# Mixer steps in another order, late constants on another queue, VectorE's low parts in the gating layer, and a merged final norm

## The diff under test

It moves steps in the mixer's list (latent norm and VectorE's gate step earlier, rotary key step later, key sums and key scaling earlier, two steps of the linear attention heads ahead of the convolution taps). Four loads of constants go from ScalarE's queue to SyncE's, behind the first four granules. In the gating layer all low halves of u0 and u1 go from GpSimd to VectorE, GpSimd takes up its low halves with go0, and the spatial product stands ahead of u1 and no longer inside it. The final norm is done inside the last feed-forward layer, by half tiles, with ScalarE and VectorE each scaling and storing one half.

```diff
         put("cq", 1, "uturn", 0)
-        put("u1", 0, "cnorm", second=True)
+        put("ckvg", 3, "gate0")
+        put("u1", 0, "cnorm")
         put("u1", 1, "gate1")
-        put("u1", 1, "krope", second=True)
         put("u1", 2, "cturn")
         put("u1", 3, "gate1b")
+        put("uq0", 1, "krope", second=True)
         put("uq0", 1, "uturn", 1)
         put("q", 0, "gate2")
         put("q", 0, "qss", 0, second=True)
         put("q", 2, "gate3")
         put("ukv0", 0, "qss", 1, second=True)
         put("k", 0, "qrope", second=True)
-        put("v", 0, "kss", second=True)
-        put("v", 2, "kmul")
+        put("ukv1", 0, "kss")
+        put("v", 1, "kmul")
...
             put("o", 1, "m1b", h, 6 * h, second=True)
-            put("o", 1, "m4b", h, 6 * h + 4, second=True)
+            put("o", 1, "m4b", h, 6 * h + 4)
...
-            turned_last = [(w + "b", v) for w, v in first_parts[g] if w in ("c5", "m5")]
+            steps += [("m5b", v) for w, v in first_parts[g] if w == "m5"]
+            turned_last = [("c5b", v) for w, v in first_parts[g] if w == "c5"]
...
                 st.load(sp, g)
+                if g == LOOK - 1:
+                    first = P + 8
+                    sp.dma_start(m.consts[:, first:], I["c_consts"][:, first:]).then_inc(rows_in, 16)
+                    sp.dma_start(m.rows[:, :], I["v_rows"]).then_inc(rows_in, 16)
+                    sp.dma_start(sel[:, :, :], I["c_sel"]).then_inc(rows_in, 16)
+                    sp.dma_start(m.wr[:, :, :], I["w_router"][0].rearrange("(k p) n -> p k n", p=P)).then_inc(m.wr_in, 16)
...
-            act.dma_start(m.consts[:, first:], I["c_consts"][:, first:]).then_inc(rows_in, 16)
-            act.dma_start(m.rows[:, :], I["v_rows"]).then_inc(rows_in, 16)
-            act.dma_start(sel[:, :, :], I["c_sel"]).then_inc(rows_in, 16)
-            act.dma_start(m.wr[:, :, :], I["w_router"][0].rearrange("(k p) n -> p k n", p=P)).then_inc(m.wr_in, 16)
...
-                elif what == "gate1":
+                elif what == "gate0":
                     dve.wait_ge(*evac_at["ckvg"][1])
                     dve.wait_ge(gates_ready, 1)
...
-        dense(name, I["a_w_in_2"][0], n0, by_dve=(0, 4) if name[0] == "v" else ())
+        dense(name, I["a_w_in_2"][0], n0, by_dve=(0, 4))
...
-            for i, name in enumerate(order + ["go0", "go1"]):
-                for g in at[name] if i else []:
-                    if g + look <= last + 1:
-                        st.split_lo(pool, g + look)
-                if name == "v1":
-                    pool.wait_ge(var_ready, 1)
-                    pool.tensor_scalar(bvar[:, :], bmv[:, :, 1], EPS, None, ALU.add).then_inc(rs_ready, 1)
-                    pool.wait_ge(rs_ready, 1)
-                    pool.tensor_tensor(brs[:, :], bvar[:, :], m.half[:, 0:T], ALU.pow).then_inc(rs_ready, 1)
+            pool.wait_ge(var_ready, 1)
+            pool.tensor_scalar(bvar[:, :], bmv[:, :, 1], EPS, None, ALU.add).then_inc(rs_ready, 1)
+            pool.wait_ge(rs_ready, 1)
+            pool.tensor_tensor(brs[:, :], bvar[:, :], m.half[:, 0:T], ALU.pow).then_inc(rs_ready, 1)
+            for g in range(at["go0"][0], last + 2):
+                st.split_lo(pool, g)
...
+            def spatial():
+                pe.wait_ge(v_ready, T)
+                pe.wait_ge(wsp_ready, 1)
+                for q in range(G_GROUPS):
+                    mm = pe.matmul(ps[:, 4 + q // 2, (q % 2) * SEQ:(q % 2 + 1) * SEQ], wsp[:, q, :],
+                                   vt[:, :, q * P:(q + 1) * P], start=True, stop=True)
+                    if q % 2:
+                        mm.then_inc(sp_ps, 1)
...
                 if i >= 2:
                     pe.wait_ge(z_act, T * (i - 1))
+                if name == "u1":
+                    spatial()
...
-                    if name == "u1" and j == 0:
-                        pe.wait_ge(v_ready, T)
...
+                if i == 0:
+                    for g in at["u0"]:
+                        st.split_lo(dve, g)
             link(ins)
             for t in range(T):
                 ins = dve.bn_aggr(bmv[:, t, :], bst[:, t, :, :].rearrange("p i s -> p (i s)"))
             ins.then_inc(var_ready, 1)
+            st.split_lo(dve, at["u1"][0])
             dve.wait_ge(rs_ready, 2)
             for t in range(T):
                 dve.tensor_scalar(vt[:, t, :], vt[:, t, :], bmv[:, t, 0:1], brs[:, t:t + 1], ALU.subtract,
                                   ALU.mult).then_inc(v_ready, 1)
+            st.split_lo(dve, at["u1"][1])
...
+                sp.dma_start(gain_row[:, :], I["final_norm_2"].partition_broadcast(P)).then_inc(gain_in, 16)
+                for t in range(T):
+                    sp.wait_ge(y_dve, t + 1)
+                    sp.dma_start(dram[:, t, 0:BANK], y[:, t, 0:BANK]).then_inc(m.out_done, 16)
+                sp.wait_ge(m.out_done, 32 * T)
...
-                act.wait_ge(x_ready, T)
-                norm_act(act, m, use + 1, range(1))
+                for t in range(T):
+                    for h in range(2):
+                        act.wait_ge(x_ready, 2 * t + h + 1)
+                        act.activation(m.xs[:, t, h * BANK:(h + 1) * BANK], m.x[:, t, h * BANK:(h + 1) * BANK], ACT.Square,
+                                       scale=float(D) ** -0.5, accum_out=halves[:, t, h:h + 1]).then_inc(half_sum, 1)
+                    act.wait_ge(scaled, 2 * t + 2)
+                    act.wait_ge(end_ready, t + 1)
+                    act.activation(y[:, t, BANK:], y[:, t, BANK:], ACT.Copy, scale=ends[:, t, 1:2]).then_inc(y_act, 1)
+                    act.wait_ge(y_act, t + 1)
+                    act.dma_start(dram[:, t, BANK:], y[:, t, BANK:]).then_inc(m.out_done, 16)
...
-                norm_pool_tile(pool, m, use + 1, 0)
+                for t in range(T):
+                    pool.wait_ge(half_sum, 2 * t + 1)
+                    pool.tensor_scalar(halves[:, t, 0:1], halves[:, t, 0:1], EPS, None, ALU.add).then_inc(first_done, 1)
+                    pool.wait_ge(mean_done, t + 1)
+                    pool.tensor_tensor(ends[:, t, 1:2], ends[:, t, 0:1], m.half[:, 0:1], ALU.pow).then_inc(end_ready, 1)
...
+                    if final:
+                        if t == 0 and h == 0:
+                            dve.wait_ge(gain_in, 16)
+                        dve.wait_ge(x_ready, 2 * t + h + 1)
+                        dve.tensor_tensor(y[:, t, h * BANK:(h + 1) * BANK], dst, gain_row[:, h * BANK:(h + 1) * BANK],
+                                          ALU.mult).then_inc(scaled, 1)
+                        if h == 1:
+                            dve.wait_ge(first_done, t + 1)
+                            dve.wait_ge(half_sum, 2 * t + 2)
+                            dve.tensor_tensor(ends[:, t, 0:1], halves[:, t, 0:1], halves[:, t, 1:2], ALU.add).then_inc(mean_done, 1)
+                        if t == 1:
+                            dve.wait_ge(scaled, 2 * h + 1)
+                            dve.wait_ge(end_ready, h + 1)
+                            dve.tensor_scalar(y[:, h, 0:BANK], y[:, h, 0:BANK], ends[:, h, 1:2], None, ALU.mult).then_inc(y_dve, 1)
...
-def final_norm(nc, m, I, out, use):
...
-        swiglu(nc, m, I, st, at, 1, 5, final=True)
-        final_norm(nc, m, I, out, 6)
+        swiglu(nc, m, I, st, at, 1, 5, out)
```

More of the change, by code:

```diff
@@ L1931, in _, with swiglu @@
                 add_to_x(dve, m, st, at, f"go{h}", [4 + 2 * h + t for t in range(T)], h)
-def swiglu(nc, m, I, st, at, l, use, final=False):
+def swiglu(nc, m, I, st, at, l, use, out=None):
     with ExitStack() as ctx:
@@ L1953, in swiglu @@
                              "sums_ready", "x_ready"))
+        final = out is not None
+        if final:
+            gain_row, gain_in = sb("gain_row", [P, D]), sem("gain_in")
+            y, halves, ends = sb("y", [P, T, D]), sb("halves", [P, T, 2]), sb("ends", [P, T, 2])
+            half_sum, scaled, first_done, mean_done, end_ready, y_act, y_dve = (
+                sem(s) for s in ("half_sum", "scaled", "first_done", "mean_done", "end_ready", "y_act", "y_dve"))
+            dram = out[0].rearrange("(t p) d -> p t d", p=P)
         g0 = at[f"ffn{l}"]
@@ L2035, in _ @@
             if final:
-                sp.dma_start(m.final_gain[:, :], I["final_norm_2"].partition_broadcast(P)).then_inc(m.gain_in, 16)
+                sp.dma_start(gain_row[:, :], I["final_norm_2"].partition_broadcast(P)).then_inc(gain_in, 16)
[3 more added lines that the diff above has]
+                sp.wait_ge(m.out_done, 32 * T)
         @block.scalar
@@ L2558, in program @@
         diff_attention(nc, m, I, st, at, 4)
-        m.final_gain, m.gain_in = sb("final_gain", [P, D]), sem("final_gain_in")
-        swiglu(nc, m, I, st, at, 1, 5, final=True)
-        final_norm(nc, m, I, out, 6)
+        swiglu(nc, m, I, st, at, 1, 5, out)
 _INS = ["x", "w_in", "w_a_out", "w_b_out", "w_uq", "w_ukv", "w_c_out", "w_out", "w_router", "w_e_gate", "w_e_up",
```

## The computation

```python
x = x + mixer(x)              # three branches: gated linear attention, convolution, latent attention
x = x + expert_choice_ffn(x)  # 16 experts, each takes its top 32 tokens
# second block: gmlp_mixer, swiglu, diff_attention, swiglu
u, v = split(gelu(rms_norm(x) @ w_in)); v = layer_norm_gain(v, v_gain)
z = einsum('gts,bcsgd->bctgd', w_sp * causal, v) + b_sp
x = x + (u * z) @ w_out
...
c_q, c_kv = latent parts of rms_norm(x) @ w_in            # in the mixer
qh = rms_norm(c_q) @ w_uq ; kv = rms_norm(c_kv) @ w_ukv
qh, kh = rope_tail(rms_norm(qh)), rope_tail(rms_norm([k_nope, k_r]))
...
return rms_norm(x, final_norm)
```

## The kernel as it stood

| quantity | before |
|---|---|
| time, median of 3 runs | 1555.95 us (1554.91 to 1558.05) |
| profiled execution, its own time | 1553.9 us |
| its span | 1552.1 us |
| TensorE busy | 1343.7 us (87%) |
| VectorE, ScalarE, GpSimd busy | 518.9, 482.3, 216.6 us |
| mean granted TensorE clock | 0.937 |
| low half of a granule 128x2048, VectorE | 2331 ns |
| the same on GpSimd | 4648 ns |
| DMA rate, mean, and in the expert stage | 288 GB/s, about 432 GB/s |

### Profiler output for the unedited kernel

The page is one execution under the profiler, slowest core; times in us unless marked ns, Lnnn a source line. Parts: engine busy times, 40 slices in busy tenths (PEclk is TensorE's granted clock), DMA queues, the critical chain, the costliest instruction groups (busy, mean ns, idle before and its releaser), DMA issues. The chain is left out here.

```text
span 1552.1 us, 17920 instructions
## 1 busy us (share of the span) xinstructions
PE 1343.7 (87%) x7120; PEld 853.9 (55%) x7120; DVE 518.9 (33%) x878; ACT 482.3 (31%) x737; POOL 216.6 (14%) x132
## 2 busy tenths in 40 slices
PE   7999999998777776667776777999999999999998
PEld 7778878633222221222222222877888777788886
DVE  5897768310000000000000000645333436653333
ACT  6656564310000000000000000635444467564442
POOL 0010000000000000000000000761322171113221
PEclk9999999999888888888889888999999999999999
DMA  7564437999999999999999999845555454265640
GB/s 247 171 183 117 115 128 290 388 423 431 430 432 432 434 429 433 430 429 432 432 431 433 433 429 421 311 144 187 193 181 197 145 201 138 96 213 169 202 161 28
DMA packets 117793, 446.83 MB, mean 288 GB/s; under 512 B 8552, under 2 KB 61160, under 8 KB 98544
## 3 DMA queue, kind: packets, MB, share of 16 engines
q1 hardware_dynamic: 116112, 445.29, 74.0%
q10 hardware_dynamic: 1632, 0.88, 0.2%
HBM read 445.10 MB, written 1.05 MB: 287 GB/s over the span
## 5 line engine op out<-in xcount | busy, mean ns | idle before, releaser
L1488 PE MATMUL ps<-sb_ring,sb_consts 128*32 128x384 f32 x1776 | 193.9, 595 | 82.9 <-DMA sb_ring<-w_e_up 45.7
L170 PE MATMUL ps<-net_whi,sb_xhi 128*128 128x512 f32 x480 | 190.6, 397 | 1.5 <-DVE sb_xlo L2433 1.0
L172 PE MATMUL ps<-net_whi,sb_xlo 128*128 128x512 f32 x480 | 187.6, 391 | 0.0
L171 PE MATMUL ps<-net_wlo,sb_xhi 128*128 128x512 f32 x480 | 187.5, 391 | 0.0
L1509 PE MATMUL ps<-sb_e_ring,sb_hT 128*32 128x512 f32 x540 | 180.7, 649 | 2.3 <-DMA sb_e_ring<-w_e_down 2.2
L1488 PEld LDWEIGHTS ps<-sb_ring,sb_consts 128*32 128x32 f32 x1776 | 63.3, 130 | 213.6 <-issue 108.9
L1509 PE MATMUL ps<-sb_mid,sb_hT 128*32 128x512 f32 x180 | 107.0, 758 | 55.9 <-DMA sb_e_ring<-w_e_down 55.1
L1978 ACT ACTIVATE net_whi<-sb_ring 128x2048 fp32r<-128x2048 f32 x64 | 122.1, 1916 | 58.4 <-PE ps L172 55.4
L1589 DVE TENSOR_TENSOR sb_sg<-ps,sb_sg 128x384 f32<-128x384 f32 x16 | 8.9, 558 | 358.5 <-PE ps L1488 358.5
L1991 DVE TENSOR_TENSOR net_wlo<-sb_ring,net_whi 128x2048 fp32r<-128x2048 f32 x46 | 107.1, 2331 | 58.2 <-ACT net_whi L1978 58.2
L1991 POOL TENSOR_TENSOR net_wlo<-sb_ring,net_whi 128x2048 fp32r<-128x2048 f32 x18 | 83.7, 4648 | 215.7 <-ACT net_whi L1978 215.7
(11 more groups left out here) (368 smaller groups left out, 1947.6 us busy)
## 6 DMA issues: line engine op xcount, KB each, us to landing
sb_ring<-w_e_gate SPq DMA_DIRECT2D x28, 3072.0 KB, 39.1
sb_e_ring<-w_e_down SPq DMA_DIRECT2D x46, 1536.0 KB, 35.2
sb_ring<-ffn_w_gu SPq DMA_DIRECT2D x88, 512.0 KB, 4.5
sb_ring<-w_e_up SPq DMA_DIRECT2D x14, 3072.0 KB, 38.9
sb_ring<-w_e_up SPq DMA_DIRECT2D x20, 1536.0 KB, 40.7
sb_mid<-w_e_up SPq DMA_DIRECT2D x16, 1536.0 KB, 42.0
sb_mid<-w_e_down SPq DMA_DIRECT2D x15, 1536.0 KB, 32.4
sb_ring<-ffn_w_down SPq DMA_DIRECT2D x22, 1024.0 KB, 4.8
```

The costliest lines, as they stand in the source:

```text
L170: pe.matmul(out, hi, whi, start=start, stop=False)
L171: pe.matmul(out, hi, wlo, start=False, stop=False)
L172: return pe.matmul(out, lo, whi, start=False, stop=stop)
L1488: mm = pe.matmul(ps[j * CAP:(j + 1) * CAP, GATE if i < 4 else UP, 0:FJ], xgs[:, k, :], rows[:, q * E_FF + j * FJ:q * E_FF + (j + 1) * FJ], ...
```

## Measured

Run time went down by 1.1%.

The changed kernel takes 1539.26 us (median of 3 runs, 1538.22 to 1540.79) against 1555.95 us before, a ratio of 0.9893 with a 95% interval of 0.9879 to 0.9907. It is 16.7 us faster. Its profiled execution has a span of 1536.4 us, 15.7 us less than that of before.

What follows compares the result with a forecast made beforehand. TensorE was taken to bound the kernel on both sides of the expert stage, the weights' DMA inside it. Mixer 8, gating layer 3.5 and end 2 us sum to 13.5, less 1 us: 1543.5 us, range 1539 to 1549.

Steps and rivals of the forecast that it cites:

- the mixer: Ahead of the expert stage: TensorE's two waits, the lower clock and small waits go, 8 us gained in all.
- the gating layer: Normalisations of v shrink from 10.13 to about 2 us with GpSimd quiet, TensorE's 1.99 us wait goes; 3.5 us gained.
- the end: Final norm after the last sum: half-size squares, scalings and stores on two queues should save 2 us.
- 1 us was taken off: Whole kernel: deduction of 1 us from the summed gain of 13.5 us for waits that reappear.
- The wait at the latent product: Mixer: TensorE's 2.5 us wait for the latent turn's low part goes, with 1.7 us lost to lower clock behind it.
- The wait at the first attention turns: Mixer: TensorE's 2.5 us wait for the scaled keys is covered by key scaling a granule earlier.
- Small waits in the heads and the start: Mixer: small waits in the heads and a start with less in front of the weights, put at 1.5 us.
- its weight stream follows the mixer: Expert stage, bounded by the weights' DMA: a mixer that ends earlier moves everything behind it.
- pays for VectorE's new work: Gating layer: quicker normalisations pay for VectorE's four low halves of 2.3 us each and the earlier spatial product.
- The way to a slower kernel: DMA stream swallows the mixer's gain, normalisations keep 10 us: near 1561 us; chance of slower by over 0.2%: 0.04.

## Looking back

### Why the prediction was right

I forecast 1543.5 us (1539 to 1549) and the kernel took 1539.26 us: the direction and the main mechanism hold, the gain was put 4.2 us too low, and the time lies just inside the range; one of its three runs, 1538.22 us, lies outside. The terms erred both ways. In the profiled executions the mixer gave 10.1 us for 8 forecast, the gating layer 4.0 us for 3.5, the end 0.6 us for 2, and the expert stage 1.0 us where 1 us was taken off; that the sum comes so near is in part luck.

**The main cause** is the new order of the mixer's steps. Put into the kernel before by itself, it took 1545.66 us against 1556.06 us, 10.4 of the 16.7 us. TensorE bounds this part, and the small steps of the other engines came too late for it in three places.

**The wait at the latent product (2.5 us, with 1.7 us of lower clock).** Forecast as gone, and gone. I put it down to the latent norm and the gate step being a granule late. With the gate step alone put back the whole 2.5 us returned (1543.27 us): ScalarE stood 4.15 us for a VectorE step of 0.16 us and had a table load of 1.28 us behind it, ahead of the latent high parts. With all latent steps back the kernel took 1543.69 us, no more in any measurable way. So the gate step has to be early; whether moving it alone would have been enough was not tried.

**The wait at the first attention turns (2.5 us).** Forecast as covered; 0.4 us is left. With the key sums and the key scaling put back the wait was 2.5 us again and the stage 2.1 us longer. The whole kernel then took 1544.01 us, 4.8 us above the changed one; the other 2.7 us are not explained. Its profiled execution, the longest of four, spent 3.7 us more in the expert stage.

**Small waits in the heads and the start, put at 1.5 us, were the mis-sized term.** They came to 4.2 us. Of this 2.6 us lie between the first attention turns and the convolution's turn, where TensorE had waited four times, 2.0 us in all, for VectorE's scaled rows and low parts of a head, which stood behind convolution taps or a weight's low half in its list. The other 1.6 us lie ahead of the latent turn. There 0.5 us is a wait for the latent norm that is gone, and about 1 us is the late constants: the first weight product starts at 11.9 and 12.2 us in the two profiles with them on ScalarE's queue and at 10.9 to 11.3 us in the six with them behind the weights on SyncE's. That the heads' moves made the 2.6 us was read from the traces; no run took them or the constants' move away alone.

**The expert stage passes the gain on.** I said that its weight stream follows the mixer. It starts 10.1 us earlier and takes 671.7 us against 672.7 us; over all eight profiles its length lies between 670.7 and 675.4 us, with no tie to how early it starts. The 1 us taken off for waits that reappear was not needed.

**The gating layer, put at 3.5 us, gave 4.0 us.** The reason was right: with GpSimd making low halves at the same time, each normalisation of v takes 5.1 us, without it 0.77 us. That the time saved there pays for VectorE's new work does not add up in my own numbers (8.1 us saved, 9.2 us for four low halves); there was room because VectorE had idle time, 7.4 us in one piece ahead of its second statistics of v in the kernel before. The two moves of this layer depend on each other. The stage took 76.6 us with neither and 72.6 us with both. With all else changed, the low parts' move alone gave 74.5 us (1541.68 us for the whole kernel) and the earlier spatial product alone 78.5 us (1545.54 us). By itself the earlier product is a cost, as I had booked it, 1.9 us here, because TensorE then waits 4.1 us for the slow normalisations; once these are quick it gives 1.9 us. Where it is missing, TensorE waits 1.5 us for the mixed u: VectorE's four mixing instructions take 5.70 us beside GpSimd's low halves, against 1.68 us undisturbed. They take 6.02 us in the changed kernel too, but end 2.8 us ahead of their reader there. The Trainium skill, "SBUF — State Buffer", section "Who interferes with whom", says that VectorE and GpSimd share one pair of ports, that whichever instruction starts first holds it to its end, and that VectorE needs it for a tensor_scalar in a fast mode or, beside a GpSimd instruction that reads SBUF, for two inputs in SBUF. The traces agree: 5.1 us for an instruction of 0.77 us beside GpSimd instructions of 4.8 us.

**The end, put at 2 us, gave 0.5 us** from the start of TensorE's last product to the end of the span (7.8 to 7.3 us). I counted the halved pieces and not the order of the lists. From the last sum on, the smaller pieces save 1.2 us, but that sum comes 0.7 us later behind the product, because VectorE first works on half tiles that were ready earlier. ScalarE scales and issues the first tile's store ahead of squaring the third half, 1.3 us after its sum was there; this holds the last square back by about 0.2 us more. No run took the merged norm away alone; the lengths are from the traces.

**The way to a slower kernel** that I named did not come about: the expert stage did not swallow the gain, and the normalisations did not keep their 10 us. Its terms, some 5 us twice less 2 us, come to 1564 us and not 1561 us, unless the old wait for the mixed u is taken off as well. With the low parts left on GpSimd the first of them measured 4.1 us, and the second, a wait for u1's low halves, did not appear.

### What to carry to other kernels

Where every engine walks a fixed list, look for the long idle time of an engine that is not the bottleneck and for the small instruction that ends it: here 0.16 us of VectorE work held ScalarE for 4.15 us and TensorE for 2.5 us, and putting that one step back cost 4.0 of the 16.7 us. Price a move on VectorE or GpSimd by what runs on the other at the same moment, and place a burst of VectorE work where GpSimd is quiet. Test moves that depend on each other in all combinations: here the earlier product lost 1.9 us without the quick normalisations and won 1.9 us with them. When the last tile's tail is split in pieces, look whether an earlier tile's pieces stand ahead of it in a list; here they held the last sum back by 0.7 us. Giving the last tile's steps the first place should win that back, which no run tried.

### What the hardware showed

The same gap of TensorE has two prices. A gap of 2.5 us at the same place was followed by a mean granted clock of 0.66 over 5 us in the kernel before and with all latent steps back, and by a clock of 1.00 with the gate step alone back. The gap of 2.5 us at the first attention turns had 1.00 behind it in both profiles that show it. At the mixed u a gap of 2.0 us was followed by 0.66 over 5 us in the kernel before, and by 0.76 and 0.90 over two stretches of 5 us with the mixer's order alone changed, which comes to the same 1.7 us lost.

The start has two prices too. The first weight products of two profiled executions, the changed kernel's and then that of the kernel with the spatial product put back inside u1, in the timeline:

```profile
10.90 0.50 PE L170 MATMUL ps<-mix_whi,sb_xhi 128*128 128x512 f32 x1 [0.80 <-DVE mix_wlo L158]
11.24 0.40 PE L171 MATMUL ps<-mix_wlo,sb_xhi 128*128 128x512 f32 x1
```

```profile
11.64 0.63 PE L171 MATMUL ps<-mix_wlo,sb_xhi 128*128 128x512 f32 x1
12.07 0.63 PE L172 MATMUL ps<-mix_whi,sb_xlo 128*128 128x512 f32 x1
12.50 0.63 PE L170 MATMUL ps<-mix_whi,sb_xhi 128*128 128x512 f32 x1
```

In five of the eight profiled executions the first 8 to 11 weight products follow each other by 0.43 us and not by 0.23 us. That is nearly double, as at the 1.2 GHz level, although the granted clock of the stretch reads 1.00; it costs about 2 us. It is the main reason why the start to the latent turn reads 45.6 to 48.6 us in the table, and it blurs comparisons between profiled executions by that much. The Trainium skill, "TensorE: Matmul & The Clock Gate", section "What's actually happening", says that the number of slow matmuls at a kernel's start varies from run to run; these profiles agree (none in three of them, 8 to 11 in five).

GpSimd can be the one that waits: its power of two columns took 0.70 us before and 2.65 us in the changed kernel, where a VectorE low half of 2.29 us had started 0.2 us earlier. It cost nothing here: the normalised v was ready at 992.2 us, and the spatial product began at 995.1 us.
